# Seven block products in place of eight for the second layer's attention projections of latent tokens

## What was changed

In the second layer, the 512 latent tokens of every unit but the first pair's keys and values go through seven block products of 4 x (128 x 256 wide) instead of 16 products 512 wide. The context's keys and values (256 tokens) stay plain, each after the blocks of its unit. The gate is kept first and its tanh taken from the stored copy, values of the first A and C pair come by features and are transposed, and the order of norms and ropes becomes that of the first layer. Token sums go to free columns of the context part; one of the four weight sums goes to a spare part of `Q`, since the plain weights are still needed. The load of `ctx2` waits for the last block product.

```diff
-BLOCK_N = NA // 2
+BLOCK_TOKENS_OF = [NA, N]
+BLOCK_NS = [n // 2 for n in BLOCK_TOKENS_OF]
...
-def inserted_by_blocks(i):
+def inserted(layer, i):
...
+    elif kind == "A" and j == 0 and layer == 0:
+        out += by_blocks(i, "kv", 0, 6) + [("square", i, "k")] + by_blocks(i, "kv", 6) + [("norm_k", i)]
+    elif kind == "B" or j == 0:
         out += by_blocks(i, "kv")
...
+        if layer:
+            context = [[("mm", i, what, 1, k) for k in range(KT)] for what in ("k", "v")]
+            squares = [("square", i, "k")] if kind == "A" else []
+            out += context[0] + squares + context[1] + ([("norm_k", i)] if kind == "A" else [])
     values = [("v_tokens", i)] if kind == "B" or j == 0 else []
...
-def inserted(layer, i):
...
-    if layer == 0:
-        return inserted_by_blocks(i)
...
-    if kind == "B":
-        out = through("k", 2) + through("q", parts) + through("v", 2)
-        gates = through("g", parts)
-        return out + gates[:BLOCK_K] + [("v_tokens", i)] + gates[BLOCK_K:]
...
     for i in range(1, len(PAIRS)):
-        if layer == 0:
-            for at, item in block_slots(i, tiles):
-                slots[(i - 1) * tiles - 1 + at].append(item)
-            continue
...
+        for at, item in block_slots(layer, i):
             slots[(i - 1) * tiles - 1 + at].append(item)
...
+        def block_tokens_of(layer, x):
...
+            if layer == 0:
+                return ALL_BLOCKS[:, x]
+            unused = (XC, XC, U, U)[x]
+            return unused[:, x % 2 * BLOCK_K:x % 2 * BLOCK_K + BLOCK_K, N:NA]
...
+        THIRD_SUMS = Q[:, :, N:NA].rearrange("p a (b n) -> p a b n", n=P)
...
-                pool.tensor_tensor(a21, a21, a11, ALU.add).then_inc(weights_added, 1)
+                pool.tensor_tensor(a21_and_a11, a21_of, a11_of, ALU.add).then_inc(weights_added, 1)
...
-            pool.wait_ge(h_scaled, 4 * KT)
+            pool.wait_ge(pj_filled, uses[-1][6][0])
             pool.dma_start(XC[:, :, N:NA], A["ctx2"]).then_inc(ctx2_loaded, 16)
...
-                        last = mm(PJ[use[0]][:, 0:BLOCK_N], lhsT, rhs, k == 0 and product in (1, 2, 5),
+                        last = mm(PJ[use[0]][:, 0:block_n], lhsT, rhs, k == 0 and product in (1, 2, 5),
                                   k == BLOCK_K - 1, skip=product in (6, 7, 3, 4))
...
-                if layer == 0:
-                    block_tokens()
+                block_tokens(layer)
...
-                        if k == KT - 1 and which == "g":
-
-                            a, b = (0, N) if part == 0 else (N, NA)
-                            dve.wait_ge(gate_tanh, me.next("gate_tanh"))
-                            dve.scalar_tensor_tensor(SG[:, i % 2, a:b], GATE_T[:, a:b], 1.0,
-                                                     PJ[use[0]][:, 0:b - a], ALU.add, ALU.mult)\
-                                .then_inc(pj_free[use[0]], 1)
...
-                        dve.scalar_tensor_tensor(SG[:, x % 2, :], GATE_T, 1.0, SG[:, x % 2, :],
+                        dve.scalar_tensor_tensor(SG[:, x % 2, 0:nq], GATE_T[:, 0:nq], 1.0, SG[:, x % 2, 0:nq],
                                                  ALU.add, ALU.mult).then_inc(gated, 1)
```

More of the change, by code:

```diff
@@ L150, in inserted_by_blocks @@
         out += [("mm", i, what, part, k) for what in ("k", "v") for part in range(2) for k in range(KT)]
-    elif kind == "B":
+    elif kind == "A" and j == 0 and layer == 0:
+        out += by_blocks(i, "kv", 0, 6) + [("square", i, "k")] + by_blocks(i, "kv", 6) + [("norm_k", i)]
+    elif kind == "B" or j == 0:
         out += by_blocks(i, "kv")
[L153 to L156, removed]
+        if layer:
+            context = [[("mm", i, what, 1, k) for k in range(KT)] for what in ("k", "v")]
+            squares = [("square", i, "k")] if kind == "A" else []
+            out += context[0] + squares + context[1] + ([("norm_k", i)] if kind == "A" else [])
     values = [("v_tokens", i)] if kind == "B" or j == 0 else []
@@ L165, in inserted_by_blocks, with block_slots @@
     return out + ropes + [("tanh", i), ("next", i), ("gate", i)]
-def block_slots(i, tiles):
-    todo = inserted_by_blocks(i)
+def block_slots(layer, i):
+    tiles = STEPS[layer] // len(PAIRS)
+    todo = inserted(layer, i)
     early = BLOCK_K if PAIRS[i - 1][0] != "B" else 0
     room = tiles if PAIRS[i][0] == "B" else tiles - 1
-    total, done, least, before = sum(weight(x) for x in todo[early:]), 0, 0, 0
+    total, done, least, before = sum(weight(layer, x) for x in todo[early:]), 0, 0, 0
     out = [(-1, item) for item in todo[:early]]
@@ L177, in block_slots @@
         at = max(min(int(done * room / total), room - 1), least)
-        done += weight(item)
+        done += weight(layer, item)
         if item[0] == "next":
@@ L184, in block_slots, with weight @@
     return out
-def inserted(layer, i):
-    if layer == 0:
-        return inserted_by_blocks(i)
[L192 to L199, removed]
-    if kind == "B":
-        out = through("k", 2) + through("q", parts) + through("v", 2)
-        gates = through("g", parts)
-        return out + gates[:BLOCK_K] + [("v_tokens", i)] + gates[BLOCK_K:]
[L205 to L222, removed]
+def weight(layer, item):
     what = item[0]
@@ L226, in weight @@
         return 2 if item[3] == 0 else 1
-    return {"block": 1.5, "square": 0, "tanh": 0, "gate": 0, "next": 0, "vt": 0.5, "v_tokens": 2.5, "norm_k": 3, "norm_q": 3, "rope_k": 2, "rope_q": 2}[what]
+    return {"block": BLOCK_NS[layer] / 256, "square": 0, "tanh": 0, "gate": 0, "next": 0, "v_tokens": 2.5, "norm_k": 3, "norm_q": 3, "rope_k": 2, "rope_q": 2}[what]
 def late_transposes(layer, i, t):
@@ L240, in filler @@
         return item[4] < KT - 1
-    return item[0] == "vt" or item[0] == "block" and item[4] < BLOCK_K - 1
+    return item[0] == "block" and item[4] < BLOCK_K - 1
 def begins_unit(item):
     if item[0] == "mm":
-        return item[2] in ("k", "q") and item[3:] == (0, 0)
+        return item[2] == "k" and item[3:] == (0, 0)
     return item[0] == "block" and item[3:] == (0, 0)
@@ L279, in schedule @@
     for i in range(1, len(PAIRS)):
-        if layer == 0:
-            for at, item in block_slots(i, tiles):
-                slots[(i - 1) * tiles - 1 + at].append(item)
-            continue
[L284 to L293, removed]
+        for at, item in block_slots(layer, i):
             slots[(i - 1) * tiles - 1 + at].append(item)
-    tail = 1 + max(n for n in slots if any(item[0] in ("mm", "vt", "block") for item in slots[n]))
+    tail = 1 + max(n for n in slots if any(item[0] in ("mm", "block") for item in slots[n]))
     for y, item in enumerate(first_products()):
@@ L724, in build, with third_sum @@
         out_stored = sem("out_stored")
-        BLOCK_TOKENS = XC[:, :, :].rearrange("p a b -> p (a b)")\
-            .rearrange("p (x k n) -> p x k n", x=4, n=BLOCK_N)
+        ALL_BLOCKS = XC[:, :, :].rearrange("p a b -> p (a b)").rearrange("p (x k n) -> p x k n", x=4, n=BLOCK_NS[0])
+        def block_tokens_of(layer, x):
[3 more added lines that the diff above has]
+            return unused[:, x % 2 * BLOCK_K:x % 2 * BLOCK_K + BLOCK_K, N:NA]
         ADDED = ARENA_AND_RS[:, ROPE_AT + N:ROPE_AT + N + 3 * BLOCK_K * P]\
             .rearrange("p (x k n) -> p x k n", x=3, n=P)
+        THIRD_SUMS = Q[:, :, N:NA].rearrange("p a (b n) -> p a b n", n=P)
+        BLOCK_UNITS = sum(begins_unit(item) for item in schedule(0)[1]) - 1
+        def third_sum(w, layer, k):
+            return THIRD_SUMS[:, k // 2, k % 2, :] if layer else w[:, k, P:2 * P]
         def block_uses():
             units, me = [], Count()
-            for y, item in enumerate(schedule(0)[1]):
+            for y, (layer, item) in enumerate(program):
                 what = item[0]
@@ L746, in block_uses @@
                 elif what.startswith("norm_"):
-                    me.next_pj()
-                    me.next_pj()
+                    for _ in range(1 if what == "norm_q" and layer else 2):
+                        me.next_pj()
                 elif what.startswith("rope_"):
@@ L751, in block_uses, with block_parts @@
             return units
-        def block_parts(i, which, dst, src, half):
-            a = half * BLOCK_N
+        def block_parts(layer, i, which, dst, src, half):
+            block_n = BLOCK_NS[layer]
+            a = half * block_n
             if PAIRS[i][0] != "B" or which == "g":
-                return [(dst[:, a:a + BLOCK_N], src[:, 0:BLOCK_N])]
-            rows = BLOCK_N // GRID_W
+                return [(dst[:, a:a + block_n], src[:, 0:block_n])]
+            rows = block_n // GRID_W
             grid = dst[:, 0:N].rearrange("p (c r) -> p c r", r=ROWS)
             if half == 0:
-                return [(grid[:, :, 0:rows], by_columns(src[:, 0:BLOCK_N]))]
-            n = N - BLOCK_N
-            return [(grid[:, :, rows:ROWS], by_columns(src[:, 0:n])), (dst[:, N:NA], src[:, n:BLOCK_N])]
+                return [(grid[:, :, 0:rows], by_columns(src[:, 0:block_n]))]
```

(138 more changed lines are left out.)

## The computation

```python
def layer(x, cx, c_silu, cctx_silu, norm_w, ada_w, ada_b, w_in, w_out, qn, kn, rpb, sink, cos, sin, need_ctx):
    ...
    hx = rmsnorm(x, norm_w) * (1 + scale[:, None, :]) + shift[:, None, :]
    hc = rmsnorm(cx, norm_w) * (1 + scale_c) + shift_c
    px = split_cols(hx @ w_in)
    pc = split_cols(hc @ w_in)
    ya, yca = global_gqa(px[0], px[1], px[2], pc[0], pc[1], pc[2], cos, sin, qn, kn, need_ctx)
    yb, ycb = neighbourhood_attn(px[3], px[4], px[5], pc[3], pc[4], pc[5], rpb, need_ctx)
    yc_, ycc = window_gqa(px[6], px[7], px[8], pc[6], pc[7], pc[8], cos, sin, sink, need_ctx)
    ux = jnp.concatenate([ya, yb, yc_], axis=-1) * jax.nn.silu(px[9])
    x = x + gate[:, None, :] * (ux @ w_out)
    if need_ctx:
        ...
    return x, cx
```

## The kernel as it stood

| | before |
|---|---|
| median of 3 runs | 2948.24 us (2947.05 to 2950.22) |
| profiled execution: own time, span | 2947.87 us, 2946.1 us |
| busy over the span: TensorE, its weight loads, VectorE, ScalarE, GpSimd | 2827.5, 1492.0, 1339.8, 757.1, 183.9 us |
| stretch 775:955 (second layer, pairs B): TensorE, VectorE, ScalarE, GpSimd busy | 180.00, 90.33, 54.11, 18.09 us |
| stretch 955:1115 (second layer, pairs A) | 150.60, 111.55, 77.24, 16.90 us |
| stretch 1115:1250 (second layer, pairs C) | 131.13, 77.75, 47.96, 3.25 us |

### Profiler output for the unedited kernel

One profiled execution on the slowest core, in us unless ns is written; L12 is line 12 of the kernel. 1 busy time (PEld: TensorE's weight loads), 2 busy tenths in 40 slices (PEclk: granted clock), 3 DMA queues, 4 the chain that ended last, 5 costly groups with the idle time before them and its releaser, 6 DMA issues.

```text
span 2946.1 us, 33385 instructions
## 1 busy us (share of the span) xinstructions
PE 2827.5 (96%) x13144; PEld 1492.0 (51%) x13144; DVE 1339.8 (45%) x2544; ACT 757.1 (26%) x1375; POOL 183.9 (6%) x225
## 2 busy tenths in 40 slices
PE   7999899999999999999999989999999999999998
PEld 3555555655555556576444544444444434444442
DVE  2796775775356674664476641112114523121112
ACT  4234454440223452423351120000002132000001
POOL 2323211100011110000000000000000000000000
PEclk9999999999999999999999999999999999999999
DMA  7344222111245442111110249999992217999996
GB/s 314 101 156 152 86 74 84 36 72 57 92 148 174 137 152 91 44 72 71 63 58 15 78 193 398 421 421 422 421 421 104 100 58 301 410 422 421 422 421 283
DMA packets 90670, 586.56 MB, mean 199 GB/s; under 512 B 10192, under 2 KB 10192, under 8 KB 29232
## 3 DMA queue, kind: packets, MB, share of 16 engines
q1 hardware_dynamic: 69696, 502.56, 42.3%
q0 software_dynamic: 20848, 82.26, 8.4%
HBM read 582.68 MB, written 2.10 MB: 198 GB/s over the span
## 4 chain that ended last, share of the span: by engine, by line
PE 70%; DVE 5%; ACT 1%; issue 1%; DVEq 0%; ACTq 0%
PE BIG L1062 45%; PE PJ L1062 11%; PE BIG L1855 4%; PE PT L1391 2%; PE PT L1407 2%; PE PT L1062 1%; PE BIG L1374 1%; PE PJ L1111 1%; PE BIG L1378 1%; PE PT L1831 1%; DVE ARENA L2898 0%; DVE ARENA L2897 0%; ACT ARENA L2059 0%; PE BIG L1367 0%; PE PT L1811 0%
## 5 line engine op out<-in xcount | busy, mean ns | idle before, releaser
L1062 PE MATMUL BIG<-ARENA 128*64 128x512 f32 (+3 forms) x2608 | 539.7, 461 | 4.8 <-DVE ARENA L2920 2.5
L1062 PEld LDWEIGHTS BIG<-ARENA 128*64 128x64 f32 (+1 forms) x2608 | 281.0, 168 | 250.1 <-issue 224.3
L1062 PE MATMUL PJ<-HT,W 128*128 128x512 f32 (+2 forms) x1040 | 399.8, 533 | 7.3 <-DVE ARENA L2589 2.6
L1062 PE MATMUL BIG<-HT,W 128*128 128x512 f32 (+1 forms) x768 | 319.7, 577 | 2.4 <-DVE ARENA L2755 2.1
L1062 PE MATMUL BIG<-W,ARENA 128*64 128x512 f32 (+1 forms) x1280 | 282.0, 573 | 0.9 <-DVE ARENA L2801 0.9
L1062 PEld LDWEIGHTS PJ<-HT,W 128*128 128x128 f32 x1040 | 193.6, 193 | 165.9 <-issue 127.7
L2949 DVE SCALAR_TENSOR_TENSOR XC<-BIG,MOD,XC 128x512 f32<-128x512 f32 x128 | 90.2, 746 | 379.4 <-PE BIG L1855 379.4
L2070 ACT ACTIVATE ARENA<-PT 128x512 f32<-128x512 f32 (+1 forms) x264 | 144.9, 583 | 416.3 <-PE PT L1391 416.0
L1062 PEld LDWEIGHTS BIG<-HT,W 128*128 128x128 f32 x768 | 146.2, 191 | 172.2 <-issue 164.8
L1062 PEld LDWEIGHTS BIG<-W,ARENA 128*64 128x64 f32 (+1 forms) x1280 | 107.4, 142 | 160.9 <-issue 154.8
L2618 DVE TENSOR_REDUCE STAT<-BIG 128x1 f32<-128x512 f32 (+5 forms) x240 | 169.8, 724 | 39.5 <-PE BIG L1378 34.5
(11 more groups left out here) (305 smaller groups left out, 3031.3 us busy)
## 6 DMA issues: line engine op xcount, KB each, us to landing
ARENA<-in_exp_w SPq DMA_DIRECT2D x168, 1024.0 KB, 18.2
W<-in_exp_w SPq DMA_DIRECT2D x144, 1024.0 KB, 16.7
W<-in_units SPq DMA_DIRECT2D x89, 1024.0 KB, 4.9
HT<-in_exp_w SPq DMA_DIRECT2D x72, 1024.0 KB, 22.0
ARENA<-in_mod_rows POOLq DMA_DIRECT2D x76, 512.0 KB, 4.5
W<-in_mod_rows POOLq DMA_DIRECT2D x52, 512.0 KB, 4.4
ARENA<-in_bias_b POOLq DMA_DIRECT2D x16, 384.0 KB, 4.6
XC<-in_x SPq DMA_DIRECT2D x1, 3072.0 KB, 10.0
```

Source lines behind the costliest of these rows:

```text
L1062: ins = pe.matmul(out, lhsT, rhs, start=start, stop=stop, skip_group_check=skip)
```

## Timing with the edit

New time over old: 1.0061, so slower.

The changed kernel takes 2966.85 us (2966.45 to 2969.07), the kernel before 2947.90 beside it: 1.0061 of it, with an interval of 1.0047 to 1.0074. It is 19 us slower; 24 us faster had been forecast.

What follows compares the result with a forecast made beforehand. TensorE, busy throughout the second layer's attention, was taken as the bound: 29 us of columns saved plus 5 of waits removed less 10 of new stalls made 24 us faster, 2924 us, range 2914 to 2937.

Steps and rivals of the forecast that it cites:

- The price of the columns: Second layer's latent products: 0.215 us per 256-wide instruction, saving 1.7 us on each of 17 weight units, 29 us.
- Waits removed: Second layer: layer 0's order of rope and norms removes part of the scores' 7.9 us wait for rope, 5 us.
- New stalls of about 10 us: Second layer: block products hold banks only 1.7 us, so TensorE waits for evictions queued on VectorE, about 10 us.
- the queue: Second layer: evictions stand on VectorE behind softmax and two modulation rows, through 5.2 us after the step's products began.
- the way to the other side: Second layer: VectorE, loaded with evictions and slowed by GpSimd, stalls TensorE over 1 us in 48 steps; about 2956 us, slower 0.04.

## Looking back

### Why the prediction was wrong

The main cause: in the changed kernel TensorE waits 31.9 us in the second layer until a block product is read out of its bank, 27.4 of them for VectorE, and eight instructions behind a long wait take 3.78 us instead of 1.89, half the clock. With two banks used by turns, a result must be read while the next product runs: that is 1.7 us with block products, 6.9 us with the plain products before. The evictions stand in VectorE's queue behind the softmax, behind two rows of the modulation (1.28 us each), and in the three longest waits also behind a softmax scaling that GpSimd's weight additions hold up (1.71 instead of 0.49 us). With seven eighths of the row sums and three quarters of the weight additions left out the kernel took 2938.6 us, 10.5 us faster than the kernel before and not 19 slower: these two loads account for some 29 of the 43 us between forecast and outcome. The kernel before with the same sums left out was not run; its TensorE idles 17.1 us in the layer, at a granted clock of 1.00, so what shorter loads would give back there is not known, but that idle time is about the most.

- **The price of the columns: held.** The forecast took 0.215 us for a 256-wide instruction and 1.7 us saved on each of 17 weight units. Eight such instructions follow one another in 1.72 to 1.73 us in the changed kernel, 0.216 each, which makes 27.7 us (17 times 32 x 0.429 less 56 x 0.216) where 29 had been put down. With both loads shortened and the clock at 1.00, TensorE's busy time in the layer was 23.2 us below that of the kernel before.
- **Waits removed: held, and a little larger.** The scores' wait for rope went from 7.9 to 0.4 us; 5 had been put down.
- **New stalls of about 10 us: this is the step that failed.** They measured 31.9 us at the block products. The forecast had named the queue, with VectorE free only 5.2 us after the step's products began, but it then priced the stalls by the first layer, where waits for VectorE's evictions of block products were 1.9 us (3.3 with ScalarE's). That layer is not the same case. Its products last 2.6 us (eight instructions of 0.32), one row and not two stands ahead in its B steps, and a B step holds some 2.3 products and not 3.5. Worked out from the 5.2 us themselves, a bank that is asked for again 3.4 us after the step's products begin waits about 1.8 us. In the step with the long wait the products begin with the last two instructions of the fifth product, so its bank is asked for after 2.2 us; with the 1.2 us by which the addition holds up VectorE and 0.4 for the eviction itself, an estimate from these rows is 4.6 us. The trace has 4.5 us, three times.
- **The clock: left out of the sum.** Behind a wait of 4.5 us the granted clock was 0.84 over the next 15 us, and eight instructions took 3.78 us instead of 1.89. Over the layer, the changed kernel's instructions were busy 554.8 us; the same ones, with rows and additions shortened and the clock at 1.00, 542.9 us.
- **GpSimd: named as slowing VectorE, but not priced in the sum.** It stood only in the way to the other side: over 1 us of waiting in each of 48 steps, about 2956 us, with 0.04 for slower. That way had the right mechanism and another shape: 11 waits for VectorE's evictions of up to 4.5 us, and 2966.85 us. Additions on a quarter of the columns, and nothing else, gave back 11 us, with the longest wait down from 4.5 to 3.3 us.

The order counts as well as the length. With the modulation rows moved behind the products, nothing left out, the kernel took 2953.7 us, 4.7 us slower than the kernel before. Waits for evictions fell to 10.9 us, but the outputs then came late on VectorE, and transposes waited 10.7 us for them. The same move on the plain kernel cost 7.5 us. With the rows moved and the additions shortened it took 2939.6 us.

What is left is not attributed in full. Even with both loads shortened, 13.1 us of waits for evictions stay, 9.4 for VectorE and 3.7 for ScalarE. The forecast had already put down 10 us of new stalls, so they explain only some 3 of the 14 us that still lack. In the profiles the second layer was then 14.9 us shorter than before, 9 less than forecast: TensorE's busy time fell by 23.2 us and not 29, and its idle time rose by 8.3 us and not 5 (10 of new stalls less 5 of waits removed). Most of the rest lies outside the layer, in code that is the same: behind the layer the profile takes 1591.9 instead of 1587.4 us, with the same 6,187 instructions of TensorE busy 1544.5 instead of 1539.4 us, and in the stretch from 200 to 220 us behind the layer's end the granted clock is 0.69 instead of 0.91. Why it fell further there is not shown; the other profiles take 1587.4 to 1592.5 us behind the layer. That the remaining waits vanish with a third bank or another split of evictions between the two engines was not tried.

The Trainium skill, "SBUF — State Buffer", section "SBUF: two separate sides", states that GpSimd shares one pair of ports with VectorE, when VectorE works in a two-port mode or with two inputs from SBUF, as an exclusive lock, which whoever starts first keeps for the whole instruction. The trace agrees that one waits for the other, and by its start times not on which: the scaling that began 0.15 us before the addition ended 0.29 us after it, 1.2 us late, while evictions from PSUM beside another addition kept their length, two in 0.74 us.

### What to carry to other kernels

Fewer multiplications by smaller products also means that each bank is asked for sooner, and that there are more evictions; before counting the saved columns, take the longest stretch for which the evicting engine is busy elsewhere in a step, and compare it with the time for which the banks last. A stall that a similar stage hardly showed is no bound where the products are shorter or the queue ahead longer. A wait of some microseconds in the middle of a busy stretch should be priced with the half-speed stretch behind it, by a row that shows one.

### What the runs showed of the hardware

Behind a wait of 4.5 us in the middle of a busy stretch the clock fell: the granted clock of the next 15 us was 0.84, and eight 256-wide instructions took 3.78 us, twice the 1.89 at full clock, so 1.2 instead of 2.4 GHz. In the run with both loads shortened, whose waits for evictions last up to 1.4 us, the granted clock of the second layer was 1.00. The Trainium skill, "TensorE: Matmul & The Clock Gate", section "What's actually happening", gives these two levels, the lower as the default that activity releases; the trace agrees with the two levels, and the lower one followed the wait.

GpSimd's additions lengthened VectorE's operations on SBUF while they ran: a softmax scaling 1.71 instead of 0.49 us, a modulation row up to 2.12 instead of 1.28 us. VectorE's evictions from PSUM beside them were not longer: 0.42 us with or without.
